# Feed-forward up tiles: the upper weights meet both token parts in one product of 512 columns

### What does this kernel compute?

```python
T = 256; D_MODEL = 1024; D_FF = 2816          # 22 tiles of 128 hidden columns

def swiglu(u, w1, w3, w2):
    return (jax.nn.silu(u @ w1) * (u @ w3)) @ w2
...
for l in range(DEPTH_2):                       # 2 layers
    h = h + 0.5 * swiglu(rms_norm(h, ffn1_norm[l]), ffn1_w1[l], ffn1_w3[l], ffn1_w2[l])
    h = h + token_mixer_2(rms_norm(h, mix_norm[l]), ...)
    h = h + 0.5 * swiglu(rms_norm(h, ffn2_norm[l]), ffn2_w1[l], ffn2_w3[l], ffn2_w2[l])
return rms_norm(h, final_norm)
```

### What was edited?

`u_hi` and `u_lo` become two views of one tensor, in which both parts of a block of the input lie side by side. For the up tiles 2 to 21 of each feed-forward, one product of 512 columns takes the upper weights against both parts, and one of 256 columns adds the lower weights against the upper part. The gate and the up half have a bank each, so two pairs of banks take turns. VectorE adds the two 256-column sums of the gate bank into SBUF, ScalarE takes Silu there, VectorE adds the sums of the up bank, and the multiplications read both from SBUF. An up tile now waits until the hidden tile two before it is finished, where it waited for the one four before it.

```diff
--- before.py
+++ after.py
@@ -178,8 +178,8 @@
         with nc.sbuf_tensor("w_hi", [P, SPLITS, SLOT], F32R) as w_hi:
             pass
         w_area = sb("w_area", [P, SPLITS * SLOT])
-        u_hi = sb("u_hi", [P, KD, T], F32R)
-        u_lo = sb("u_lo", [P, KD, T], F32R)
+        u_both = sb("u_both", [P, KD, 2, T], F32R)
+        u_hi, u_lo = u_both[:, :, 0, :], u_both[:, :, 1, :]
         with nc.sbuf_tensor("hid_area", [P, 8 * T], F32) as hid_area:
             pass
         hid_hi = sb("hid_hi", [P, 4, T], F32R)
@@ -637,12 +637,14 @@
                     at, base = FFN_AT[f], (l * 2 + f) * FT
                     for n, (kind, i) in enumerate(FFN_SLOTS[0:-2]):
                         if kind == "up":
-                            act.wait_ge(sig("ffn_ps"), base + i + 1)
-                            if i >= 2:
-
-                                act.wait_ge(sig("hid_mid"), base + i - 1)
-                            A.activation(sa2[:, i % 2, :], bank(4 + i % 4)[:, 0:T],
-                                         ACT.Silu).then_inc(sig("silu2_ready"), 1)
+                            if i < 2:
+                                act.wait_ge(sig("ffn_ps"), base + i + 1)
+                                A.activation(sa2[:, i, :], bank(4 + i)[:, 0:T],
+                                             ACT.Silu).then_inc(sig("silu2_ready"), 1)
+                            else:
+                                act.wait_ge(sig("up_gate_ready"), (l * 2 + f) * (FT - 2) + i - 1)
+                                A.activation(sa2[:, i % 2, :], sa2[:, i % 2, :],
+                                             ACT.Silu).then_inc(sig("silu2_ready"), 1)
                             if i == 2:
                                 act.wait_ge(sig("hidT_ps"), l * 2 + f + 1)
                                 A.copy(hid_hi[:, 0:2, :],
@@ -1180,6 +1182,12 @@
                     at, base = FFN_AT[f], (l * 2 + f) * FT
                     for n, (kind, i) in enumerate(FFN_SLOTS[0:-2]):
                         if kind == "up":
+                            b0 = 6 - 2 * (i % 2)
+                            if i >= 2:
+                                dve.wait_ge(sig("hid_mid"), base + i - 1)
+                                dve.wait_ge(sig("up_gate_ps"), (l * 2 + f) * (FT - 2) + i - 1)
+                                V.tensor_reduce(sa2[:, i % 2, :], bank(b0).rearrange("p (s t) -> p t s", s=2), X,
+                                                ALU.add).then_inc(sig("up_gate_ready"), 1)
                             if i == 2:
 
                                 dve.wait_ge(sig("hidT_hi"), l * 2 + f + 1)
@@ -1187,8 +1195,12 @@
                                     V.tensor_tensor(hid_lo[:, j, :], bank(0)[:, j * T:(j + 1) * T],
                                                     hid_hi[:, j, :].bitcast(F32),
                                                     ALU.subtract).then_inc(sig("hid_done"), 1)
+                            if i >= 2:
+                                dve.wait_ge(sig("ffn_ps"), base + i + 1)
+                                step(V.tensor_reduce(hid[:, i % 2, :], bank(b0 + 1).rearrange("p (s t) -> p t s", s=2), X,
+                                                     ALU.add))
                             dve.wait_ge(sig("silu2_ready"), base + i + 1)
-                            b = bank(4 + i % 4)[:, T:]
+                            b = bank(4 + i)[:, T:] if i < 2 else hid[:, i % 2, :]
                             if i < 2:
 
                                 V.tensor_tensor(hid[:, i, :], b, sa2[:, i, :], ALU.mult).then_inc(sig("hid_mid"), 1)
@@ -1824,8 +1836,19 @@
                             w = split(at + n)
                             if i >= 4:
 
-                                pe.wait_ge(sig("hid_done"), base + i - 3)
-                            pair(w, bank(4 + i % 4), sig("ffn_ps"))
+                                pe.wait_ge(sig("hid_done"), base + i - 1)
+                            elif i == 3:
+                                pe.wait_ge(sig("hid_mid"), base + 2)
+                            for g in range(2):
+                                b = bank(6 - 2 * (i % 2) + g)
+                                for k in range(KD):
+                                    a = g * 1024 + k * P
+                                    last = k == KD - 1
+                                    mm(b, w[0][:, a:a + P], u_both[:, k, :, :].rearrange("p s t -> p (s t)"),
+                                       start=k == 0, stop=False)
+                                    mm(b[:, 0:T], w[1][:, a:a + P], u_hi[:, k, :], start=False, stop=last,
+                                       free=int(last and g == 1),
+                                       ready=(sig("up_gate_ps"), sig("ffn_ps"))[g] if last else None)
                             if i == 2:
                                 pe.wait_ge(sig("hid_mid"), base + 2)
                                 for t in range(TT):
```

### Where does the old version spend its time?

How to read it: one execution, slowest core, us unless ns; L and a number is a source line. 1 busy time by engine, 2 the same in 40 slices (tenths; PEclk the granted TensorE clock), 3 DMA queues, 4 the chain that set the end, 5 groups by cost and what they waited for, 6 DMA issues and landing times.

```text
span 2397.5 us, 28400 instructions
## 1 busy us (share of the span) xinstructions
PE 2026.2 (85%) x12394; PEld 1414.0 (59%) x12394; DVE 823.2 (34%) x1053; ACT 596.3 (25%) x698; POOL 0.2 (0%) x4
## 2 busy tenths in 40 slices
PE   7999997666666667666666899999999999989998
PEld 3586673222222222222222799888999999888998
DVE  4423523000000000000001655566555555557554
ACT  3311201000000000000001433563434433554333
POOL 0000000000000000000000000000000000000000
PEclk9999998888888877778888899999999999999999
DMA  9137255999999999999999445434544545434542
GB/s 395 71 145 329 88 236 216 436 429 432 433 430 432 433 429 434 431 429 434 431 429 430 156 180 197 185 124 152 199 176 176 224 176 195 186 120 150 197 181 97
DMA packets 34092, 660.82 MB, mean 276 GB/s; under 512 B 3784, under 2 KB 4296, under 8 KB 6224
## 3 DMA queue, kind: packets, MB, share of 16 engines
q1 hardware_dynamic: 31984, 651.60, 66.0%
q10 hardware_dynamic: 2016, 7.84, 0.9%
HBM read 658.38 MB, written 1.05 MB: 275 GB/s over the span
## 4 chain that ended last, share of the span: by engine, by line
PE 63%; DMA 29%; DVE 5%; ACT 2%; issue 1%; SPq 0%; ACTq 0%; DVEq 0%
PE ps L1329 62%; DMA ring_b<-experts_dram 19%; DMA ring<-experts_dram 9%; PE ps L1338 1%; DVE ring_lo L1104 1%; ACT w_hi L579 1%; DVE mixer_area L1254 0%; DVE att_area L1250 0%; ACT att_area L700 0%; ACT expert_area L558 0%; DVE tail L942 0%; DVE u_lo L1145 0%; DVE tail L949 0%; ACT u_hi L610 0%; DVE area_h L1084 0%
## 5 line engine op out<-in xcount | busy, mean ns | idle before, releaser
L1104 DVE TENSOR_TENSOR ring_lo<-ring,w_hi 128x2048 fp32r<-128x2048 f32 x168 | 384.9, 2292 | 242.0 <-ACT w_hi L579 242.0
L1329 PE MATMUL ps<-u_hi,w_hi 128*128 128x256 f32 x1536 | 435.5, 284 | 0.0
L1329 PE MATMUL ps<-u_hi,ring_lo 128*128 128x256 f32 x1536 | 432.8, 282 | 0.0
L1329 PE MATMUL ps<-u_lo,w_hi 128*128 128x256 f32 x1536 | 432.0, 281 | 0.0
L579 ACT CAST w_hi<-ring 128x2048 fp32r<-128x2048 f32 x168 | 320.0, 1905 | 201.5 <-PE ps L1329 200.4
L1329 PEld LDWEIGHTS ps<-u_lo,w_hi 128*128 128x128 f32 x1536 | 291.5, 190 | 1.8
L1329 PEld LDWEIGHTS ps<-u_hi,w_hi 128*128 128x128 f32 x1536 | 289.7, 189 | 2.5 <-issue 0.7
L1329 PEld LDWEIGHTS ps<-u_hi,ring_lo 128*128 128x128 f32 x1536 | 289.5, 188 | 0.0
L1329 PE MATMUL ps<-ring,area_h 128*32 128x512 f32 (+1 forms) x1088 | 185.3, 768 | 70.4 <-DMA ring<-experts_dram 62.6
L1329 PE MATMUL ps<-ring_b,area_h 128*32 128x512 f32 x1024 | 160.9, 792 | 81.0 <-DMA ring_b<-experts_dram 72.6
L558 ACT COPY expert_area<-ps 128x1024 f32<-128x1024 f32 x16 | 16.2, 1012 | 616.3 <-PE ps L1329 616.3
(11 more groups left out here) (311 smaller groups left out, 2126.6 us busy)
## 6 DMA issues: line engine op xcount, KB each, us to landing
ring<-stream_dram SPq DMA_DIRECT2D x116, 2048.0 KB, 8.0
ring_b<-experts_dram SPq DMA_DIRECT2D x48, 4096.0 KB, 31.0
ring<-experts_dram SPq DMA_DIRECT2D x48, 4096.0 KB, 31.0
area_n<-norm_rows_dram ACTq DMA_DIRECT2D x6, 512.0 KB, 4.5
tail<-filt_out_dram SPq DMA_DIRECT2D x1, 1536.0 KB, 6.5
tables<-tabs_dram ACTq DMA_DIRECT2D x1, 1408.0 KB, 13.2
tabs<-tabs_dram ACTq DMA_DIRECT2D x1, 1296.0 KB, 10.4
x_tok<-x_dram SPq DMA_DIRECT2D x1, 1024.0 KB, 9.7
```

Source lines behind the costliest of these rows:

```text
L1104: V.tensor_tensor(ring_lo[:, n % RING, :], ring[:, n % RING, :], upper_part(n).bitcast(F32), ALU.subtract).then_inc(sig("alone_ready") if ...
L1329: ins = M.matmul(out, lhsT, rhs, start=start, stop=stop, **more)
```

### How long did it take before?

| | |
|---|---|
| time, median of 3 | 2400.56 us (2399.16 to 2401.48) |
| the profiled execution | 2399.33 us, its span 2397.5 us |
| PE busy | 2026.2 us (85%), 12394 products |
| PEld busy | 1414.0 us (59%) |
| DVE busy | 823.2 us (34%) |
| ACT busy | 596.3 us (25%) |
| chain that ended last | PE 63%, DMA 29%, DVE 5%, ACT 2% |

### What was predicted before the run?

The prediction took TensorE alone to set the time where the change acts. Closer spacing of products (-8.5 us) and waits at feed-forward ends (+2 us) summed to -6.5 us, so 2394 us, with a range of 2388 to 2399 us.

### Did it help?

About level: a run takes 0.2% less time than it did.

The changed kernel takes 2394.85 us, the median of 15 runs (2393.46 to 2396.63), against 2400.11 us before (15 runs beside it). The ratio is 0.998 with a 95% interval of 0.9972 to 0.9988: 5.3 us less, and the interval reaches from 2.9 to 6.7 us. The profiled execution of the changed kernel has a span of 2393.5 us.

A forecast was written before the change was run, and what follows sets the result against it.

The forecast's parts named there:

- That TensorE alone bounds the feed-forward: In a feed-forward, TensorE was said to be busy for all 168.80 us and VectorE for only 95.51 us.
- The gain in spacing: In up tiles, one product of 512 columns replacing two of 256 saves 0.0067 us at 1280 places, 8.5 us less.
- The half as many loads of upper weights: In up tiles, the halved loads of upper weights bring nothing more, since they were hidden already.
- The sums of 0.69 us and the short passes of 0.42 us on VectorE: Per two up slots and a down slot, VectorE has 12.2 us of work against some 16.8 us of TensorE.
- The wait at the end of three of four feed-forwards: Behind slot 28, an extra 2.29 us split makes tile 21 perhaps 0.7 us late for the last down products: 2 us back.
- The way to the slower side: VectorE falls behind the 2-deep banks, some 0.5 us in each of 40 tile pairs: 2412 us; slower by over 0.2%: 0.07.
- The sum, 8.5 - 2 = 6.5 us: Whole kernel: 8.5 us less from spacing and 2 us back from waits, so 2394 us.
- faster by over 0.2%: Outcome class for the whole kernel's time, given a chance of 0.68.

### Why was the prediction right, and where it missed?

The main cause of the measured 5.3 us: TensorE fills the feed-forwards, and one product of 512 columns behind one load is spaced 5.3 ns closer than two of 256. With the wide product made two of 256 columns again, and all else of the change kept, the kernel took 2401.77 us, so that width, with the load that it saves, is worth 6.9 us; two up slots (96 products of 256 columns before, 64 products now) went from 11.25 back to 11.41 us. A new wait of TensorE at the end of three of the four feed-forwards gives back some 2.4 us of it.

- That TensorE alone bounds the feed-forward: right, but for the waits at the ends below. In the second feed-forward it was busy for 167.69 of 168.10 us in the changed kernel, at a granted clock of 1.00, while VectorE's work went from 95.5 to 120.6 us. In the last feed-forward this slowed nothing: with all of VectorE's new work and two products of 256 columns it took 183.52 us, and 183.51 us before the change.
- The gain in spacing, 0.0067 us at each of 1280 places (a place is where two products became one), 8.5 us: the mechanism was right, and this is the term that was mis-sized. It measured 0.0053 us and 6.8 us. The prediction took 0.2313 us and 0.1190 us, each from a slot in which all products have the same width, and added them; the changed slots alternate the two, and a place with its product of lower weights took 0.3516 us instead of 0.3503. With the eight wide products put first and the eight narrower ones behind them, two up slots took 11.14 us and the kernel 2391.63 us, so the order is part of the price. That run also lets eight products in a row take the same two tensors, and whether the widths or the tensors weigh more was not tested alone.
- The half as many loads of upper weights bring nothing of their own: as forecast, no stretch here shows a gain from them beyond that of the width, but loads and width cannot be told apart where each product has its own load. What a run did show is how near the load is. With the 512 columns cut into 384 and 128, the kernel took 2459.49 us, and two such up slots 12.95 us, 0.405 us for each place with its product of lower weights; the product of 128 columns cost about 0.11 us by an estimate from those spacings. Products of only 32 columns in an earlier stage, each with a load of 128 columns, are 0.109 us apart. The Trainium skill, page "TensorE: Matmul & The Clock Gate", section "LDWEIGHTS (loading the stationary operand)", gives a load as its columns over 1.2, which is 107 ns for 128 columns; both spacings agree, while the rows of the loads themselves have 0.19 us each and overlap. The same page, section "Back-to-back issue gap", gives, for a product in isolation and a warm engine, a gap of columns over 2.4 plus 2.5 ns. An estimate by that formula has one product fewer save 2.5 ns a place, 3.2 us in all; the traces show 5.3 ns, with 231 ns for 512 columns where the formula has 216, and the measurement decides.
- The sums of 0.69 us and the short passes of 0.42 us on VectorE: right, 0.684 and 0.690 us for the two sums and 0.425 us for a short pass.
- The wait at the end of three of four feed-forwards, where VectorE splits one more weight slot (2.29 us) ahead of the last hidden tiles, 2 us back: right, and a little small. TensorE's products waited 0.4 to 0.64 us there for the lower part of tile 21, the last up tile, 1.6 us in all, and these feed-forwards gained 0.84 to 1.07 us where the one without the wait gained 1.76 us, 2.4 us in sum. With that split cut in two and its second half moved behind tile 21, the waits of the products were gone, the three feed-forwards were 2.0 us shorter in all, and the kernel took 2392.33 us.
- The way to the slower side, VectorE falling behind the pairs of banks all along: it did not come. No product in the middle of a feed-forward waited; down slots began right behind the up slots, 11.25 us for two up slots and 5.55 us for the down slot, without a gap.

The sum, 8.5 - 2 = 6.5 us, came close to 5.3 us. Of the 1.2 us between them, the smaller gain in spacing explains 1.7 us and the larger loss at the ends takes another 0.4 us; the rest, 0.9 us the other way, no run here explains, and it is within the noise of the times. So the mechanism was right, but that the sum came out within about 1 us is in part luck. So is "faster by over 0.2%": 5.3 us is 0.22%, and the interval, 0.12 to 0.28%, reaches to both sides of that line.

### What carries over to other kernels?

Where TensorE is busy all the time, price a merge of products by the spacing of starts at each width, and not by durations or by the number of instructions: the columns stay, and only some nanoseconds a product go. Take the spacing from the order in which the products will run, since the same products in turns and in runs of eight are not priced the same (11.25 and 11.14 us here for two slots). And when work is added to an engine that is far from full, look for the one place where it already has an extra piece: here a 2.29 us split near the end of three feed-forwards turned harmless sums into the only new wait.

### What did the runs show of the hardware?

- Spacing of fp32r products with a load each, at a granted clock of 1.00: for 512 columns 0.231 us in a down slot and 0.230 us in a run of eight on the same tensors; for 256 columns 0.1175 us in such a run, 0.119 us in the order of three of the kernel before, and some 0.120 us between wide ones by an estimate.
- Cutting 512 columns into 384 and 128 instead of 256 and 256 cost 57.7 us over 1280 places, 0.045 us each (0.048 us in the spacing of the up slots, since the waits at the ends of the feed-forwards went), with equal columns, products and loads. In the trace the delay appears one product late: the product behind the narrow one starts on time, and the one after it comes 0.05 us late.
- Products of 32 columns in plain f32, each with a load of 128 columns, are 0.109 us apart at a granted clock of 1.00.
